# The order of 30 sorted experts in a float32 mixture-of-experts kernel

## The edit

The sort is turned round: place 2 gets the expert with the fewest tokens and place 31 the one with the most. The capacities are mirrored with it: places 2 to 15 now have 2 blocks, 16 to 29 have 3 and 30 and 31 have 4, where before places 2 and 3 had 4, 4 to 17 had 3 and 18 to 31 had 2. There are 84 blocks a layer either way.

```diff
     by_place = [3 * TB] * FIXED + [0] * n
     for nth in range(n):
-        by_place[FIXED + nth] = TB * (2 + (nth < FULL + LARGE) + (nth < FULL))
+        by_place[FIXED + nth] = TB * (2 + (nth >= n - FULL - LARGE) + (nth >= n - FULL))
     return by_place
...
             late = key[:, FIXED:NE]
-            link(tt(cmp[:, 0:NSORT, 0:NSORT], late.unsqueeze(1).to_broadcast([P, NSORT, NSORT]), late.unsqueeze(2).to_broadcast([P, NSORT, NSORT]), ALU.is_gt))
+            link(tt(cmp[:, 0:NSORT, 0:NSORT], late.unsqueeze(1).to_broadcast([P, NSORT, NSORT]), late.unsqueeze(2).to_broadcast([P, NSORT, NSORT]), ALU.is_lt))
...
-                link(ts(cap, nth[:], float(FULL + LARGE), float(TB), ALU.is_lt, ALU.mult))
-                link(ts(up_to[:], nth[:], float(FULL), float(TB), ALU.is_lt, ALU.mult))
+                link(ts(cap, nth[:], float(NSORT - FULL - LARGE), float(TB), ALU.is_ge, ALU.mult))
+                link(ts(up_to[:], nth[:], float(NSORT - FULL), float(TB), ALU.is_ge, ALU.mult))
```

## What the kernel has to compute

```python
def hierarchical_moe(h, w_group, b_group, w_expert, b_expert, w_gate_up, w_down):
    ...
    g_sel = jnp.argmax(g_logits, axis=-1)          # one of 4 groups
    ...
    top_v, top_i = lax.top_k(e_logits, 2)          # two of its 8 experts
    gate = (g_w[:, None] * jax.nn.softmax(top_v, axis=-1)).reshape(-1)
    ...
    def expert_block(args):
        xb, e = args
        gu = xb @ w_gate_up[e]                     # 1024 -> 2 x 512
        return (jax.nn.silu(gu[:, :512]) * gu[:, 512:]) @ w_down[e]   # 512 -> 1024
    ...
    y = jnp.zeros((n_tok, dm), h.dtype).at[tok_s].add(y_s)
```

## The kernel as it stood

| | |
|---|---|
| time, median of 3 runs (lowest to highest) | 2447.85 us (2444.11 to 2449.39) |
| the profiled execution: its time, its span | 2444.17 us, 2442.4 us |
| TensorE matmul busy (PE) | 2030.9 us, 83% |
| VectorE, ScalarE, GpSimd busy | 37%, 16%, 17% |
| expert matmuls, gate-up (line 1209), down (line 1224) | 666.8 us, 332.4 us |
| memory read and written | 472.96 MB, 34.65 MB |
| experts of layer 0: first to last expert matmul | 646.33 to 1201.89 us |
| experts of layer 1: first to last expert matmul | 1843.81 to 2402.80 us |

### Profiler output for the unedited kernel

One profiled execution on the slowest core, in us unless ns is written; L12 is line 12 of the kernel. 1 busy time (PEld: TensorE's weight loads), 2 busy tenths in 40 slices (PEclk: granted clock), 3 DMA queues, 4 the chain that ended last, 5 costly groups with the idle time before them and its releaser, 6 DMA issues. The chain is left out here.

```text
span 2442.4 us, 47696 instructions
## 1 busy us (share of the span) xinstructions
PE 2030.9 (83%) x20916; PEld 1305.5 (53%) x20916; DVE 899.6 (37%) x1726; ACT 394.9 (16%) x899; POOL 405.8 (17%) x481
## 2 busy tenths in 40 slices
PE   6899999988599999877604999959968999997782
PEld 4676666665357777444302444424444676664441
DVE  2545554543621111111223799992154111111113
ACT  3222222222211111000010000003241111100000
POOL 2111111101122322211103000001012222221110
PEclk9999999979699999889855999988978999998986
DMA  8000000003599999999734110000066999999996
GB/s 296 1 1 1 1 0 0 0 1 160 204 346 390 394 387 384 396 395 399 296 50 116 35 35 17 17 0 1 0 267 246 351 391 393 370 398 397 397 396 261
DMA packets 114425, 500.06 MB, mean 205 GB/s; under 512 B 57688, under 2 KB 75148, under 8 KB 97848
## 3 DMA queue, kind: packets, MB, share of 16 engines
q1 hardware_dynamic: 95840, 455.14, 48.3%
q0 software_dynamic: 15488, 33.61, 4.1%
q10 hardware_dynamic: 2904, 8.44, 0.9%
HBM read 472.96 MB, written 34.65 MB: 208 GB/s over the span
## 5 line engine op out<-in xcount | busy, mean ns | idle before, releaser
L1209 PE MATMUL ps<-wgu,xT 128*32 128x256 f32 x10752 | 666.8, 398 | 106.1 <-issue 103.7
L1209 PEld LDWEIGHTS ps<-wgu,xT 128*32 128x32 f32 x10752 | 412.1, 115 | 324.5 <-issue 167.7
L1352 DVE TENSOR_TENSOR hh<-sg,ps 128x128 f32<-128x128 f32 x168 | 66.7, 397 | 800.6 <-ACT sg L1045 800.3
L1224 PE MATMUL ps<-wd,hhT 128*32 128x256 f32 x5376 | 332.4, 379 | 4.2 <-DVE hhT L1356 1.7
L1108 POOL DMA_INDIRECT y_rows<-my,yidx x168 | 166.8, 993 | 833.6 <-ACT my L1039 833.6
L1224 PEld LDWEIGHTS ps<-wd,hhT 128*32 128x32 f32 x5376 | 211.4, 110 | 93.9 <-issue 16.1
L1657 DVE SCALAR_TENSOR_TENSOR acc<-u,wt,acc 128x1024 f32<-128x1024 f32 x192 | 230.3, 1278 | 0.0
L1045 ACT ACTIVATE sg<-ps 128x128 f32<-128x128 f32 x168 | 46.6, 278 | 777.6 <-PE ps L1209 777.6
L700 PE MATMUL ps<-w_in_sb,hn 128*128 128x512 f32 (+1 forms) x384 | 146.7, 537 | 9.8 <-DVE hn L527 9.8
L759 PE MATMUL ps<-w_out_sb,m_yT 128*128 128x512 f32 x256 | 113.7, 603 | 4.4 <-DVE state L670 3.0
L706 PEld LDWEIGHTS ps<-hn,w_in_sb 128*128 128x128 f32 x1024 | 116.3, 192 | 1.0 <-issue 0.5
(11 more groups left out here) (298 smaller groups left out, 1837.0 us busy)
## 6 DMA issues: line engine op xcount, KB each, us to landing
wgu<-in_moe_w_gate_up SPq DMA_DIRECT2D x64, 4096.0 KB
wd<-in_moe_w_down SPq DMA_DIRECT2D x64, 2048.0 KB
wgu<-y_rows SPq DMA_DIRECT2D x32, 512.0 KB, 9.9
w_in_sb<-in_w_in SPq DMA_DIRECT2D x4, 2048.0 KB, 14.0
h_rows<-m_h ACTq DMA_DIRECT2D x16, 512.0 KB, 2.7
w_out_sb<-in_w_out SPq DMA_DIRECT2D x1, 4096.0 KB, 29.3
wa<-in_conv_w_pw SPq DMA_DIRECT2D x8, 512.0 KB, 4.3
wg<-in_conv_w_pw SPq DMA_DIRECT2D x8, 512.0 KB, 5.5
```

The lines of the kernel that those rows point to most:

```text
L1209: mm = pe.matmul(ps[TB * g:TB * g + TB, GU + n % 2, 0:2 * P].rearrange("p (a f) -> p a f", a=2), xT[:, q % 2, j, TB * tl:TB * tl + TB], wg ...
L1224: mm = pe.matmul(ps[TB * g:TB * g + TB, Y + n % 2, 0:D // 4], hhT[:, n % 2, TB * j:TB * j + TB], wd[:, q % 2, j, D // 4 * g:D // 4 * g + D ...
L1352: tt(hh[:, n % 2, :].rearrange("q (k f) -> q k f", k=KF), by_k(sg[:, n % 2, :]), by_k(ps[:, GU + n % 2, P:2 * P]), ALU.mult).then_inc(hh_r ...
```

## Expected

The weight stream was taken to bound the expert stage, not TensorE. Per layer 14.6 - 7 - 2.6 = +5 us, taken as +4 to +5, +8 to +9 in all, gave 2456 us, range 2446 to 2467.

## Measured

The edit cost 0.57% of the run time.

The changed kernel takes 2459.89 us (median of 5 runs, 2458.84 to 2464.80) against 2447.62 us before (median of 5, 2444.11 to 2449.39). The ratio is 1.0057, with a 95% interval of 1.0042 to 1.0071: slower by 14 us, and by 10 to 17 us within the interval. The ratio is taken from all the runs; the two medians alone differ by 12.3 us. The profiled executions differ by 15.6 us in span (2442.4 to 2458.0 us).

A forecast was written before the change was run, and what follows sets the result against it.

The forecast's parts named there:

- the gap of the stream that closes at the start: Loads of places 4 and 5 no longer wait for buffers held by 4-block experts; stream gains 7 us a layer.
- The bound: Expert stage: the weight stream bounds, not TensorE; about 17.5 us an expert at 389 GB/s.
- the granted clock: In the stretches of 3 and 4 blocks: 1.00 before, and should be 1.00 again.
- The loss at the end: From arrival of place 30's weights to layer end: 29.8 us before, then 43.8 plus 0.6 to drain, 14.6 more.
- The gain of the stream: Per layer, 7 us from the gap at the start and 2.6 us from scattered rows falling behind the last arrival.
- 1 MB of scattered rows: Layer end: about 1 MB of the two fullest experts' rows falls behind place 30's arrival, giving the stream back 2.6 us.
- lighter loads late in the layer: Last loads of a layer run somewhat lighter, so +5 us a layer was taken as +4 to +5.
- The way to the other side: Early 2-block stretch streams faster, place 30's weights come 8 us sooner a layer; near 2440 us; faster by over 0.2%: 0.08.

## Looking back

### Why the prediction came out right, and which term was off

The main cause of the slowdown is the work that stands behind the last weight load of each layer. The experts of a layer run one after the other at places 0 to 31, each with a capacity of 2, 3 or 4 blocks of 32 tokens, and their weights come in one stream of loads with two buffers. With the two 4-block experts last, TensorE has 28.2 and 28.6 us of work left (the tail) when the stream of weights has ended, against 13.6 and 13.0 us with 2-block experts there. The other half of the change, the gap of the stream that closes at the start, gives back less than that. The kernel before with only its two ends exchanged, and the middle of the order untouched, was slower by 14.4 us (ratio 1.0059), of which an estimated 1.3 are operations added for the experiment, where the change as a whole is slower by 14 us (1.0057). The changed kernel with only its two emptiest experts moved from the start to the end took 2445.89 us (ratio 0.9994), as little as the kernel before.

**The bound.** The prediction took the weight stream as the bound in the expert stage. That holds in the stretches of 2 and 3 blocks: the share of the DMA engines in the changed kernel is 0.99 to 1.01 up to the end of the stream, while TensorE idles in the 2-block stretch (27.7 us busy in 35 at its start). In the 3-block stretch of layer 0 the granted clock was 0.98, where it had been 1.00 and was expected at 1.00 again; in the tails of the changed kernel it was 1.00. The prediction put a block at 5.2 us beside 21.9 us for four: the blocks of one expert do follow 5.2 us apart, and some 1.1 us of transposes come on top once per expert, so a 3-block expert took 16.7 us. The sum does not use this. The Trainium skill, in "HBM Reference", section Specifications (TRN2), says that a core streaming alone reaches about 425 GB/s, bounded by its 16 DMA engines. Here the rate stayed 7 to 8% below that: the stream kept 390 to 394 GB/s over 455 us and more at a share of 0.99 or 1.00, with gathers of 4 KB rows and scatters of 1 KB rows in between.

**The loss at the end.** The prediction counted from the arrival of the weights of place 30 to the end of the layer: 29.8 us before, of which 17.5 are one load and 12.3 the last expert, and 44.4 us after, so 14.6 us more. After the change it was 44.5 us in both layers, counted from the first matmul of place 30, and the work behind the end of the stream grew by 14.6 and 15.6 us. For the kernel before, the first matmuls of places 30 and 31, which both waited for their weights, show the same stretch (layer 0, then layer 1 with its last down products; place 31 of layer 0 began at 1189.60 us, and the layer ended at 1201.89):

```profile
1173.99 5.35 PE L1209 MATMUL ps<-wgu,xT 128*32 128x256 f32 x64 [2.72 <-issue]
...
2372.20 3.66 PE L1209 MATMUL ps<-wgu,xT 128*32 128x256 f32 x64 [0.53 <-issue]
...
2387.68 6.50 PE L1209 MATMUL ps<-wgu,xT 128*32 128x256 f32 x64 [3.74 <-issue]
...
2399.16 3.64 PE L1224 MATMUL ps<-wd,hhT 128*32 128x256 f32 x64
```

That is 15.6 + 12.3 = 27.9 us in layer 0 and 15.5 + 15.1 = 30.6 us in layer 1. The last load took 2 us less than the average that was put in, and the last expert of layer 1 took 2.8 us more, at a granted clock of 0.86 after its wait. The mean, 29.3 us, is near the forecast because two errors nearly cancel, which is luck. That TensorE would wait for place 30 in the changed kernel was not so (it came there without a wait), which changes nothing in the sum.

**The gain of the stream: the step that was over-sized.** The prediction let the stream end 9.6 us sooner in each layer, 7 us for the gap that closes at the start, where two 4-block experts had held the buffers, and 2.6 us for 1 MB of scattered rows that would fall behind the last load. In place of that the stream ended 2 us sooner in layer 0 and 12 us in layer 1, 7.0 us on average. Both terms were too large. (The 7 us had been read from 9 us at 224 GB/s and 21 us at 321, against 389 GB/s; these make 7.5 us.) The share did go from 0.84 to 1.01 in the 35 us at the start of layer 0, where 5.6 us had been idle. But over the whole stream, summed from windows of 2 us, the idle time fell from 6.0 to 3.0 us in layer 0 and from 8.4 to 1.5 us in layer 1, 5.0 us on average. And the bytes behind the end of the stream rose from 13.6 x 0.049 = 0.67 MB to 28.2 x 0.030 = 0.85 MB in layer 0 and from 13.0 x 0.011 = 0.14 to 28.6 x 0.042 = 1.20 MB in layer 1, by 0.6 MB on average and not by 1: the term compared the rows of the full experts with nothing, though 2-block experts have rows to scatter behind the last load too. With 0.6 MB at 389 GB/s, 1.6 us, and the idle time saved, the stream gains 6.6 us, near the 7.0 that were measured. The prediction then shaved its +5 us a layer to +4 or +5 for lighter loads late in the layer. The last load was indeed lighter (15.6 and 15.5 us for 17.5), but by the prediction's own sum that shortens the stretch of the kernel before and so makes the loss larger, not smaller. With the measured terms a layer loses 15.1 - 7.0 = 8.1 us, 16 in all, and the ratio of the times gives 14. The forecast was 8 to 9 us, 2456 us; the measured time, 2459.89 us, lay 4 us above it, inside the range of 2446 to 2467.

**The way to the other side.** It was that the stream runs faster in the 2-block stretch, and that with this stretch early the weights of place 30 come 8 us sooner. The stream is faster there: 395 GB/s from 680 to 900 us of the changed kernel, against 387 from 900 to 1187 us. But the kernel before had the same at its end, 400 GB/s from 972 to 1188 us against 390 from 731 to 972 us, so the order only moves the fast stretch. The stream did end 12 us sooner in layer 1, but only 2 us in layer 0, and 7 us on average, which pays for less than half of the 15.1 us of longer tail.

**The middle of the order.** The prediction gave no term to the middle, the 26 places between the two fullest and the two emptiest experts. With the ends of before and the middle emptiest first the kernel took 2452.43 us, 4.8 us more than before without the operations added for it; with the ends of the change the middle made 0.8 us, inside the noise. In the profile of that kernel of 2452.43 us the stream idled 6.7 us more in the two layers together than in the kernel before (11.5 and 9.6 us against 6.0 and 8.4), which is where its loss stands; 3.1 of them were at the start, where the gap of the stream was wider. With the ends exchanged and the middle left fullest first the stream idled only 0.8 us in each layer, where the changed kernel idled 3.0 and 1.5; in the changed kernel's 3-block stretch (917.7 to 1138.0 us) it moved 383 GB/s at a share of 0.99, where it had moved 389 at 1.00 (743.5 to 972.0 us) before. Why a middle with the 3-block experts last would leave more idle time stays open, and each figure is from one execution.

### What to carry to other kernels

Where a double-buffered stream of loads is the bound, work is hidden as far as it fits between loads. At the very end of the stream it is paid in full, so put the shortest work behind the last load. In this kernel two pieces of 21.9 us each, against a load spacing of some 17.5 us, opened a gap of the stream where other loads stood behind them, and moving them only moved the gap: at the start the stream idled 6 to 8 us, in front of the last two loads 9 us, and as the last two they made the tail 15 us longer. To price a change of order, write down two numbers, the time at which the stream ends and the work that is left then, and compare the bytes on both sides before claiming that some moved across.

The Trainium skill, in "Perfetto Trace Analysis", section Optimization Strategy, says that where a kernel has regimes with different bottlenecks, interleaving them may help. This kernel has such regimes, a TensorE-bound one of 4 blocks and a stream-bound one of 2; no run here placed single 4-block experts among 2-block ones, so what that gives is not known.

### What the runs showed of the hardware

The time for which a saturated stream kept the DMA engines busy differed by about 1% from stage to stage. Summed from windows of 2 us, it was 520.0 and 521.6 us in the two layers of the kernel before, 521.0 and 516.5 us in the changed one, and 519.2 us in both layers of the one with its ends exchanged, for 204.0 to 204.7 MB. The bytes differ by 0.3%, so they account for under 2 of these 5 us. What makes the rest was not tested, and each kernel was profiled in one execution. Those 5 us are as much as the terms in dispute: of the 9.1 us by which the two layers' losses differ (+12.7 and +3.6 us), 6.1 are in this busy time (+1.0 in layer 0, -5.1 in layer 1). A term of that size is read from both layers and from repeated times, not from one layer's trace.

The granted clock was 1.00 in every tail of 4-block experts. In the tails of 2-block experts it was 1.00 in layer 0 of the kernel before, 0.86 in its layer 1, and 0.91 and 0.90 in the kernel with the ends of before and the middle of the change. In the three slower tails TensorE had waited 2.6 to 3.8 us for the weights of the last place, and the first 64 gate-up products there took 6.50, 5.30 and 5.13 us for 3.64 us; in the one at 1.00 it had waited 2.2 us.
